# Mixing sums in pairs of banks, and the residual by float32 transposes, in a gMLP and conv-FFN layer on eight cores

## What was changed

The sums of a tile now lie in a pair of banks, 130 columns in each (halo and first chunk in the first, the second chunk and two columns more in the second), and behind them 130 columns for the high-by-low part. The matrix has two columns of zeros more, so that the second chunk too multiplies the high and the low matrix in one matmul: two weight loads for each of three parts. There are two pairs of banks where there were four banks, so the sums of a tile wait for the drain of the tile two before. Both steps of the drain cover both banks. In VectorE's order the drain of a panel stands ahead of the split of a panel. The products of the residual with the identity become transposes.

```diff
--- before.py
+++ after.py
@@ -32,6 +32,7 @@
     TOKENS, HALO = out.shape[0], CONV_TAPS - 1
     CH = TOKENS // P + 1
     WIDE = TOKENS + HALO
+    BOTH = P + HALO
     OWN = P - HALO
     GROUPS = gate_w.shape[1]
     AW = v_bias.shape[0]
@@ -104,12 +105,12 @@
         y = scratch[:, 0:4 * COLS].rearrange("p (c h n) -> p c h n", c=2, h=2)
 
         MIX_RING = 4
-        mixed = sb("mixed", [P, MIX_RING, WIDE])
+        mixed = sb("mixed", [P, MIX_RING, 2 * BOTH])
         normed = sb("normed", [P, 2, WIDE])
         squares = sb("squares", [P, COLS])
 
         ws = sb("ws", [P, GROUPS, P])
-        ws_split = sb("ws_split", [P, 2, GROUPS, WIDE], f32r)
+        ws_split = sb("ws_split", [P, 2, GROUPS, 2 * BOTH], f32r)
         par = sb("par", [P, params.shape[1]])
         g_mix, g_ffn = par[:, 0:KT], par[:, KT:2 * KT]
         b_u, g_v = par[:, 2 * KT:2 * KT + AT], par[:, 2 * KT + AT:2 * KT + 2 * AT]
@@ -119,7 +120,7 @@
         has_past = par[:, at + (CONV_TAPS + 1) * UP:at + (CONV_TAPS + 1) * UP + 1]
         row = sb("row", [P, AW])
         b_v, g_out = row[:, :], row[:, 0:D]
-        b_s = sb("b_s", [P, GROUPS * WIDE])
+        b_s = sb("b_s", [P, GROUPS * 2 * BOTH])
 
         ident = sb("ident", [P, P])
         ones = sb("ones", [P, P])
@@ -146,13 +147,11 @@
         V_BANKS = ((0, 1, 2), (3, 4, 5))
         U_BANKS = (0, 1, 2, 7)
         MIX_BANKS = (3, 4, 5, 6)
-        BOTH = P + HALO
         O_BANKS = U_BANKS + MIX_BANKS
         Z_BANKS = O_BANKS[:6]
         D_BANKS = (O_BANKS[6:], (2, 3))
 
         SUM_BANKS, NORM_BANKS = (6, O_BANKS[6]), (7, O_BANKS[7])
-        flat_ps = ps[:, :, :].rearrange("p b n -> p (b n)")
 
         def v_bank(f, c):
             return V_BANKS[f % 2][c]
@@ -161,7 +160,7 @@
             return U_BANKS[i % len(U_BANKS)]
 
         def mix_bank(i):
-            return MIX_BANKS[i % len(MIX_BANKS)]
+            return MIX_BANKS[2 * (i % 2)]
 
         def z_bank(j):
             return Z_BANKS[j % len(Z_BANKS)]
@@ -210,6 +209,7 @@
         v_ready = sem("v_ready")
         ws_hi_ready = sem("ws_hi_ready")
         ws_ready = sem("ws_ready")
+        ws_padded = sem("ws_padded")
         u_gelu = sem("u_gelu")
         mix_done = sem("mix_done")
         mix_half = sem("mix_half")
@@ -308,7 +308,7 @@
 
             def gated_hi(i):
                 act.wait_ge(gate_done, i + 1)
-                nc.scalar.activation(gated[:, 0, i, :], mixed[:, i % MIX_RING, :], ACT.Copy).then_inc(gated_hi_ready, 1)
+                nc.scalar.activation(gated[:, 0, i, :], mixed[:, i % MIX_RING, 0:WIDE], ACT.Copy).then_inc(gated_hi_ready, 1)
 
             act.dma_start(par[:, :], params).then_inc(par_loaded, 16)
 
@@ -464,21 +464,22 @@
             def mix_drain(i):
 
                 g = i // (AT // GROUPS)
-                into = mixed[:, i % MIX_RING, :]
+                bank = mix_bank(i)
+                sums = ps[:, bank:bank + 2, :]
+                into = mixed[:, i % MIX_RING, :].rearrange("p (h n) -> p h n", h=2)
+                bias = b_s[:, g * 2 * BOTH:(g + 1) * 2 * BOTH].rearrange("p (h n) -> p h n", h=2)
                 dve.wait_ge(mix_done, i + 1)
                 if i >= MIX_RING:
                     dve.wait_ge(gated_ready, i - MIX_RING + 1)
-                nc.vector.scalar_tensor_tensor(out=into, in0=ps[:, mix_bank(i), 0:WIDE], scalar=g_v[:, i:i + 1],
-                                               in1=b_s[:, g * WIDE:(g + 1) * WIDE], op0=ALU.mult,
-                                               op1=ALU.add).then_inc(mix_half, 1)
+                nc.vector.scalar_tensor_tensor(out=into, in0=sums[:, :, 0:BOTH], scalar=g_v[:, i:i + 1], in1=bias,
+                                               op0=ALU.mult, op1=ALU.add).then_inc(mix_half, 1)
                 dve.wait_ge(mix_half, i + 1)
-                nc.vector.scalar_tensor_tensor(out=into[:, 0:BOTH], in0=ps[:, mix_bank(i), WIDE:WIDE + BOTH],
-                                               scalar=g_v[:, i:i + 1], in1=into[:, 0:BOTH], op0=ALU.mult,
-                                               op1=ALU.add).then_inc(mix_drained, 1)
+                nc.vector.scalar_tensor_tensor(out=into, in0=sums[:, :, BOTH:2 * BOTH], scalar=g_v[:, i:i + 1], in1=into,
+                                               op0=ALU.mult, op1=ALU.add).then_inc(mix_drained, 1)
 
             def gated_lo(i):
                 dve.wait_ge(gated_hi_ready, i + 1)
-                nc.vector.tensor_tensor(gated[:, 1, i, :], mixed[:, i % MIX_RING, :], gated[:, 0, i, :].bitcast(f32),
+                nc.vector.tensor_tensor(gated[:, 1, i, :], mixed[:, i % MIX_RING, 0:WIDE], gated[:, 0, i, :].bitcast(f32),
                                         ALU.subtract).then_inc(gated_ready, 1)
 
             def add_residual(m):
@@ -572,6 +573,14 @@
                 if 0 <= f < GROUPS and (p + 1) % Q == 0:
                     for c in range(CH):
                         v_add_bias(f, c)
+                if U0 + MIX_LAG + 1 <= p < O0:
+                    i = p - U0 - MIX_LAG - 1
+                    mix_drain(i)
+                    if i >= 2:
+                        gated_lo(i - 2)
+                if p == O0 - 1:
+                    mix_drain(AT - MIX_LAG - 1)
+                    gated_lo(AT - MIX_LAG - 3)
                 if p + SPLIT < PANELS:
                     split(p + SPLIT)
                 if 0 <= f < GROUPS and (p + 1) % Q == 1:
@@ -602,13 +611,8 @@
                             op1=ALU.subtract).then_inc(ws_ready, 1)
                     dve.wait_ge(b_s_loaded, 16)
 
-                if U0 + MIX_LAG + 1 <= p < O0:
-                    i = p - U0 - MIX_LAG - 1
-                    mix_drain(i)
-                    if i >= 2:
-                        gated_lo(i - 2)
                 if p == O0 - 1:
-                    for i in range(AT - MIX_LAG - 1, AT - LATE_MIX):
+                    for i in range(AT - MIX_LAG, AT - LATE_MIX):
                         mix_drain(i)
                         gated_lo(i - 2)
 
@@ -663,6 +667,7 @@
                                             ALU.mult).then_inc(normed_ready, 1)
 
             nc.gpsimd.memset(ident[:, :], 0.0).then_inc(ident_made, 1)
+            nc.gpsimd.memset(ws_split[:, :, :, WIDE:2 * BOTH].bitcast(f32), 0.0).then_inc(ws_padded, 1)
             pool.wait_ge(ident_made, 1)
             nc.gpsimd.affine_select(out=ident[:, :], in_=ident[:, :], compare_op=ALU.not_equal, fill=1.0,
                                     base=0, pattern=[[-1, P]], channel_multiplier=1).then_inc(ident_made, 1)
@@ -689,7 +694,7 @@
             for i in range(AT):
                 pool.wait_ge(mix_drained, i + 1)
                 pool.wait_ge(u_gelu, i + 1)
-                nc.gpsimd.tensor_tensor(mixed[:, i % MIX_RING, :], mixed[:, i % MIX_RING, :], u[:, i % U_RING, :],
+                nc.gpsimd.tensor_tensor(mixed[:, i % MIX_RING, 0:WIDE], mixed[:, i % MIX_RING, 0:WIDE], u[:, i % U_RING, :],
                                         ALU.mult).then_inc(gate_done, 1)
             for m in range(1, KT):
                 pool.wait_ge(x2_squared, m + 1)
@@ -742,28 +747,22 @@
             def mix(i):
 
                 g = i // (AT // GROUPS)
-                if i < len(MIX_BANKS):
+                if i < 2:
                     pe.wait_ge(v_biased, V_TILES)
                     pe.wait_ge(mean_ready, 1)
                 else:
-                    pe.wait_ge(mix_drained, i - len(MIX_BANKS) + 1)
+                    pe.wait_ge(mix_drained, i - 1)
                 if i == 0:
                     pe.wait_ge(v_ready, V_TILES)
-                for c, (t0, t1, col) in enumerate(WS_PARTS):
+                    pe.wait_ge(ws_padded, 1)
+                for c, (bank, at, width) in enumerate(((0, 0, HALO), (0, HALO, P), (1, 0, BOTH))):
                     if i == 0:
                         pe.wait_ge(ws_ready, c + 1)
-                    cols = slice(col, col + t1 - t0)
+                    cols = slice(c * P + HALO - P if c else 0, c * P + HALO - P + width if c else HALO)
                     v_hi, v_lo = (operand[:, c, i * P:(i + 1) * P] for operand in (v[:, 0], v[:, 1]))
-                    main = ps[:, mix_bank(i), cols]
-                    if col < BOTH:
-
-                        first = mix_bank(i) * COLS + col
-                        both = flat_ps[:, first:first + 2 * WIDE].rearrange("p (s n) -> p s n", s=2)[:, :, 0:t1 - t0]
-                        nc.tensor.matmul(both, v_hi, ws_split[:, :, g, cols], start=True, stop=False)
-                    else:
-                        nc.tensor.matmul(main, v_hi, ws_split[:, 0, g, cols], start=True, stop=False)
-                        nc.tensor.matmul(main, v_hi, ws_split[:, 1, g, cols], start=False, stop=False)
-                    mm = nc.tensor.matmul(main, v_lo, ws_split[:, 0, g, cols], start=False, stop=True)
+                    both = ps[:, mix_bank(i) + bank, 0:2 * BOTH].rearrange("p (s n) -> p s n", s=2)[:, :, at:at + width]
```

(6 more changed lines are left out.)

## The program it belongs to

```python
def mixer_gmlp(h, w_in, b_in, v_norm_g, w_s, b_s, w_out):
    z = jax.nn.gelu(h @ w_in + b_in)
    u, v = jnp.split(z, 2, axis=-1)                 # 2048 features each
    v = rms_norm(v, v_norm_g)
    v = v.reshape(bsz, s // 128, 128, 4, 512)       # chunks of 128 tokens, 4 groups
    ws = jnp.where(tril_mask, w_s, 0)               # 4 x 128 x 128
    v = jnp.einsum('gts,bcsgd->bctgd', ws, v) + b_s.T[:, :, None]
    return (u * v.reshape(bsz, s, 2048)) @ w_out

def conv_ffn(h, w_up, conv_w, conv_b, w_down):
    z = causal_dwconv(h @ w_up, conv_w) + conv_b    # 3 taps, 5632 features
    g, v = jnp.split(z, 2, axis=-1)
    return (jax.nn.silu(g) * v) @ w_down

def reference(x, ...):
    x = x + mixer_gmlp(rms_norm(x, a_norm_g[0]), ...)
    x = x + conv_ffn(rms_norm(x, ffn_norm_g[0]), ...)
    return rms_norm(x, final_norm_g)
```

## Where the time went without the edit

| | |
|---|---|
| time, median of 3 runs | 385.22 us (384.94 to 385.23) |
| profiled execution, slowest core | span 383.3 us (all cores 381.0 to 383.3) |
| busy, share of the span | PE 97%, PE loads 90%, DVE 69%, ACT 56%, POOL 12% |
| chain of waits | PE 91%, DVE 3%, DMA 2%, others 4% |
| mean granted TensorE clock, all cores | 0.997 to 0.999 |
| one split of a panel | ACT 1.06 us, DVE 1.25 us |

### Its profile

How to read it: one execution, slowest core, us unless ns; L and a number is a source line. 1 busy time by engine, 2 the same in 40 slices (tenths; PEclk the granted TensorE clock), 3 DMA queues, 4 the chain that set the end, 5 groups by cost and what they waited for, 6 DMA issues and landing times.

```text
span 383.3 us, 6430 instructions; the slowest of 8 cores (381.0 to 383.3 us)
## 1 busy us (share of the span) xinstructions
PE 372.3 (97%) x2556; PEld 346.6 (90%) x2556; DVE 264.2 (69%) x398; ACT 214.6 (56%) x343; POOL 45.4 (12%) x55
## 2 busy tenths in 40 slices
PE   7889999999999999999999999999999999999994
PEld 6668888899999999999999999999999998888883
DVE  2794758547756687655599999998888887354421
ACT  4847395766553535454477667766666655434322
POOL 0442002001022150101242000000000000000001
PEclk9999999999999999999999999999999999999999
DMA  7979624343756433655554556776556545564402
GB/s 175 331 233 253 197 68 157 113 162 109 219 158 186 154 111 115 217 196 185 156 177 166 150 180 191 204 208 192 196 167 187 197 168 165 173 209 142 135 0 109
DMA packets 18606, 65.29 MB, mean 170 GB/s; under 512 B 2064, under 2 KB 2448, under 8 KB 18448
## 3 DMA queue, kind: packets, MB, share of 16 engines
q1 hardware_dynamic: 18432, 64.76, 53.7%
q10 hardware_dynamic: 144, 0.12, 0.1%
HBM read 63.82 MB, written 1.05 MB: 169 GB/s over the span
## 4 chain that ended last, share of the span: by engine, by line
PE 91%; DVE 3%; DMA 2%; issue 1%; SPq 1%; ACT 0%; POOLq 0%; POOL 0%
PE ps L710 87%; DMA w_raw<-weights 2%; DVE operand_a L518 2%; PE ps L766 1%; DVE w_lo L431 1%; PE ps L762 1%; PE ps L865 1%; PE ps L764 0%; PE ps L765 0%; SPq L253 0%; PE ps L734 0%; ACT w_hi L290 0%; PE ps L740 0%; DVE scratch L649 0%; POOLq L65 0%
## 5 line engine op out<-in xcount | busy, mean ns | idle before, releaser
L431 DVE TENSOR_TENSOR w_lo<-w_raw,w_hi 128x1024 fp32r<-128x1024 f32 x113 | 141.1, 1252 | 75.2 <-ACT w_hi L290 74.8
L290 ACT ACTIVATE w_hi<-w_raw 128x1024 fp32r<-128x1024 f32 x113 | 119.1, 1056 | 109.9 <-PE ps L710 105.1
L710 PE MATMUL ps<-operand_a,w_hi 128*128 128x258 f32 x768 | 138.4, 282 | 0.0
L710 PEld LDWEIGHTS ps<-operand_a,w_hi 128*128 128x128 f32 x768 | 119.0, 189 | 0.0
L710 PE MATMUL ps<-operand_a,w_lo 128*128 128x258 f32 x384 | 108.8, 283 | 0.0
L710 PE MATMUL ps<-operand_b,w_hi 128*128 128x258 f32 x448 | 82.3, 285 | 0.0
L710 PEld LDWEIGHTS ps<-operand_a,w_lo 128*128 128x128 f32 x384 | 72.5, 189 | 0.0
L710 PEld LDWEIGHTS ps<-operand_b,w_hi 128*128 128x128 f32 x448 | 69.4, 189 | 0.1
L710 PE MATMUL ps<-w_hi,operand_a 128*128 128x512 f32 x192 | 62.4, 402 | 4.5 <-DVE w_lo L431 3.3
L710 PE MATMUL ps<-operand_b,w_lo 128*128 128x258 f32 x224 | 63.2, 282 | 0.0
L710 PE MATMUL ps<-w_hi,operand_c 128*128 128x512 f32 x176 | 55.6, 395 | 0.0
(11 more groups left out here) (85 smaller groups left out, 311.0 us busy)
## 6 DMA issues: line engine op xcount, KB each, us to landing
w_raw<-weights SPq DMA_DIRECT2D x113, 512.0 KB, 3.4
x<-x_t SPq DMA_DIRECT2D x3, 384.0 KB, 9.5
row<-v_bias SPq DMA_DIRECT2D x1, 1024.0 KB, 12.5
out<-scratch SPq DMA_DIRECT2D x4, 256.0 KB, 2.2
b_s<-gate_bias SPq DMA_DIRECT2D x1, 516.0 KB, 11.1
w_raw<-weights SPq DMA_DIRECT2D x2, 256.0 KB, 5.2
row<-out_gain SPq DMA_DIRECT2D x1, 512.0 KB, 6.7
x<-x_t SPq DMA_DIRECT2D x2, 192.0 KB, 4.4
```

Source lines behind the costliest of these rows:

```text
L290: nc.scalar.activation(w_hi[:, p % SPLIT, :], w_raw[:, p % RAW, :], ACT.Copy).then_inc(w_hi_ready, 1)
L431: nc.vector.tensor_tensor(w_lo[:, p % SPLIT, :], w_raw[:, p % RAW, :], w_hi[:, p % SPLIT, :].bitcast(f32), ALU.subtract).then_inc(w_ready, 1)
L710: mm = nc.tensor.matmul(out_ap, left[l], right[r], start=first and n == 0, stop=last and n == 2)
```

## A guess before measuring

The prediction took TensorE to bound the kernel: 385.2 - 1.8 (mixing sums) - 1.8 (residual) + 0.4 (stall) = 382.0 us. It said 382.2 us, between 381.0 and 384.0, as the transposes' loads may be slower.

## Measured

Faster: a run takes 0.69% less time than it did.

The changed kernel takes 382.50 us (median of 4 runs, 382.22 to 382.96) where the kernel before takes 385.23 us. The ratio is 0.9931, with a 95% interval of 0.9919 to 0.9943: 2.7 us faster (2.2 to 3.1). The mean granted TensorE clock of the cores is 0.991 to 0.998.

A forecast was written before the change was run, and what follows sets the result against it.

The forecast's parts named there:

- The residual: Residual products made transposes: each half saves 8 x 0.112 = 0.9 us on TensorE, 1.8 us together.
- took a transpose for one: In the residual, a float32 product is two passes of 0.112 us each; a transpose was assumed to be one.
- The mixing sums: Six weight loads a tile instead of seven: 0.80 us becomes about 0.69; 16 tiles give back 1.8 us.
- the wider sums: Mixing matmuls over 260 columns where 128 and 128 stood: should add under 0.1 us in all.
- The stall: After the last panel, TensorE waits once, before sums 13, for the drain of 11: about 0.4 us lost.
- The two steps of the drain: VectorE's drain after the last panel: 2 x 0.48 plus about 0.1 us; the second grows from 0.35 to about 0.48.
- the steady stage has no such wait: In the steady stage the drain stands ahead of the split, so its bank is free long before; no size given.
- 0.2 us kept back: Allowance in the total, 382.2 stated instead of 382.0 us, as the loads of the transposes may be slower.
- transposes in two passes: Residual: transposes keep two passes; with delayed weight splits and the stall, about 386.2 us; chance of slower 0.06.
- weight splits held up by the earlier drain: At each of 16 panels, 0.15 us or more; with two-pass transposes and the stall, about 386.2 us; slower 0.06.

## Afterwards

### Why the prediction was right

**The main cause.** The kernel is 2.7 us faster (ratio 0.9931, 0.9919 to 0.9943) since TensorE, which is 91% of the chain of waits, loads 32 stationary operands fewer, each with its matmul: 16 in the mixing sums (one for each of the 16 feature tiles), 16 in the residual. A load less is worth about 0.09 us in the sums and 0.115 us in the residual, 3.3 us together, and one new wait of 0.65 us takes a part back. 382.2 us was forecast, 382.5 measured.

**The residual: 1.8 us were forecast, 1.8 came.** The trace before has 32 matmul records for 16 products with the identity, so a float32 product is two passes, and the prediction took a transpose for one. The profile after shows 16 records, and eight transposes in 0.86 us where eight products took 1.79. Each half saved 0.9 us (the stretch between the two halves' residuals went from 32.34 to 31.42 us, on every core alike), and with the transposes alone put into the kernel before the time fell by 1.6 us (1.1 to 2.1). The granted clock stayed at 1.00, which is 2.4 GHz, through the block:

```profile
312.20:313.20 1.00, 1.00 (x12) 1.00 (x11) 0.96 (x3) 0.57 (x1) 0.00 (x0) 1.00 0.01 4
```

(Stretch; its length; busy us of PE, PE loads, DVE, ACT, POOL; granted clock; DMA share; GB/s.) The Trainium skill, "TensorE: Matmul & The Clock Gate", Part 4: PE-mode transpose, gives about 275 ns for a 128x128 bf16 transpose within a kernel. The records here, which are float32, are 272 ns long each, close to that; but in a row they start 0.108 us apart, and that is what one costs.

**The mixing sums: 1.8 us were forecast, 1.5 came.** A tile's sums went from 0.79 to 0.70 us (means over tiles 1 to 11 on all cores), where 0.69 was expected from one tile of 0.80; 0.093 us for each of 16 tiles make 1.5 us. The term that was sized too small is the wider sums, which were to add under 0.1 us in all. The load that follows the last of a tile starts 0.125 us behind it (mean over the same tiles), where the kernel before has 0.112, and that alone is 0.2 us over 16 tiles. In a kernel that differs from the changed one only in that the matmul over 260 columns is split into two over 130 it is 0.112 again. That same kernel shows that the loads set the pace, and not the new banks or the earlier drain, nor the number of columns in all: a tile takes 0.80 us again, and about 1.7 of the 2.7 us are gone (ratio to the kernel before 0.9974, 0.9963 to 0.9985). A load always comes with its matmul in these kernels, so the runs give the price of the pair. The Trainium skill, the same page, section "LDWEIGHTS (loading the stationary operand)", gives P / 1.2 ns for a load with P columns, by which an estimate for 128 is 107 ns; the loads here start 0.11 us apart, and agree.

**The stall: 0.4 us were forecast, 0.65 came.** VectorE drains a tile's sums from PSUM in two steps, and with two pairs of banks the sums of tile 13 wait for the drain of tile 11. The place and the cause were right, the size was off. The two steps of the drain take 0.49 us each, as forecast, from 135.15 to 136.16. The prediction took the drain's 1.06 us less the 0.69 us of tile 12's sums, as if both began together. In the trace the first load of tile 12 starts at 134.89, and the drain 0.26 us later, since the last matmul of tile 11 ends only at 135.11; then the next load starts at 136.21, another 0.05 us behind the drain. So TensorE's loads stand from 135.56 to 136.21. The prediction also said that the steady stage has no such wait, and the list of waits has this one alone, on every core.

**The stall is not simply to be had back.** With the sums of tiles 13 and 15 moved into the next panels the wait for the drain was gone, but TensorE's loads then stood idle for 0.40 us, up to the end of the gelu of the last u tile, and the ratio, 0.9928, could not be told from the changed kernel's 0.9931. The trace of that kernel is 0.25 us shorter up to the residual. What a form that keeps the sums in place would give back stays open.

**The sum.** Forecast: -1.8 - 1.8 + 0.4 = -3.2 us, with 0.2 us kept back. Read from the traces: -1.5 - 1.8 + 0.65 = -2.65, and by stages -2.6. The two misses, 0.3 us in the sums and 0.25 in the stall, go the same way and make up the difference. The 0.2 us were kept back for slower transposes, and the transposes were not slower; that they covered a part of the other two misses was luck. One piece was not followed up: behind the u stage the sums of the last two tiles are 0.15 us shorter, but their stretch only 0.04. The fears that would have made the kernel slower, transposes in two passes and weight splits held up by the earlier drain, did not come true. The stall is TensorE's only wait behind the first stage on every core. In the first stage it idles 2.4 to 5.9 us for operands and weights, depending on the core, where it idled 2.2 to 5.7 before.

### What to carry to other kernels

Where one weight load follows the other with no idle time, count the loads: a matmul over few columns (2 to 130 here) takes 0.11 us with its load, whatever the columns, and two outputs that share a stationary operand belong in one matmul. Here that paid although banks had to be paired and columns of zeros added: 1.5 us less the stall of 0.65. Data that is only moved through the array in float32 should be transposed and not multiplied: here that halved its records, and eight blocks of 128x128 took 0.86 us instead of 1.79. When a buffer is doubled in size and halved in number, look for the place where its users come one right after the other. Here that was the end of a stage: the wait showed there and nowhere else, and when it was taken away a second one stood just behind it.

### What the runs showed of the hardware

A float32 transpose by the array shows as one record and one weight load, in a row 0.108 to 0.109 us apart, and its load is recorded as shorter (140 ns at the median) than those of the float32 products (192 ns):

```profile
L865 PEld LDWEIGHTS ps<-ident,x x16: 138/140/144, 312.9 to 345.2; 128*128 128x128 f32 x16
```

(Of the kernel with the transposes alone: durations in ns, least, median and largest, first and last start.) The records are shorter by 52 ns and the pace differs by only 3 to 4 ns, from 0.112 to 0.108 or 0.109 us: the distance of the starts is the price, not the length of a record.
